# The reciprocal square roots of a two-layer transformer kernel: VectorE bit-trick polynomials replaced by ScalarE Sqrt with one Newton step

## What was changed

VectorE's nine operations become five: scale and eps, then (after ScalarE's Sqrt) a reciprocal, and three for one Newton step of 1/sqrt. ScalarE gets a Sqrt behind a wait for the variance at each of these places, and, in the row norms and the modulated norms, a Sqrt of one column ahead of their first wait.

```diff
--- before.py
+++ after.py
@@ -329,7 +329,7 @@
         s_part = [sem(f"s_part{i}") for i in range(4)]
         s_ident, s_iota, s_negcopy, s_slopes = [sem("s_" + n) for n in ("ident", "iota", "negcopy", "slopes")]
         s_ct, s_cols = sem("s_rows_turned"), sem("s_cols")
-        s_ss, s_rs, s_hn0, s_hn1 = [sem("s_" + n) for n in ("ss", "rstd", "hn0", "hn1")]
+        s_ss, s_var, s_sd, s_rs, s_hn0, s_hn1 = [sem("s_" + n) for n in ("ss", "var", "sd", "rstd", "hn0", "hn1")]
         s_tp, s_tH, s_tL = sem("s_turned"), sem("s_tH"), sem("s_tL")
         s_mtD = sem("s_modulated")
         s_hi, s_lo, s_use, s_half = sem("s_hi"), sem("s_lo"), sem("s_use"), sem("s_half")
@@ -814,11 +814,18 @@
                 for a in range(2):
                     copy(dst[:, a, :], ps[bs[a]][:, 0:dst.shape[2]], up=s_ev)
 
+            def root(var):
+                w = var.shape[1]
+                act.wait_ge(*C.next(s_var))
+                S(act_op, st[:, 168:168 + w], var, ACT.Sqrt, up=s_sd)
+
             def norm(dst, src, ss, ready, junk=None):
+                S(act_op, st[:, 250:251], ones[:, 0:1], ACT.Sqrt)
                 for a in range(2):
                     for sem_, n in ready[a]:
                         act.wait_ge(sem_, n)
                     S(act_op, (junk or dst)[:, a, :], src[:, a, :], ACT.Square, accum_out=ss[:, a:a + 1], up=s_ss)
+                root(ss)
                 act.wait_ge(*C.next(s_rs))
                 copy(dst[:, 1, :], src[:, 1, :], scale=ss[:, 1:2], up=s_hn1)
 
@@ -830,12 +837,13 @@
             def headnorm(src, n):
                 m = 2 if n <= 4 else 1
                 for a in range(0, 2, m):
-                    if s_hred.name in C.n:
+                    if a:
                         act.wait_ge(*C.now(s_hred))
                     q = sc[:, 0:64 * n * m].rearrange("p (a h d) -> p a h d", a=m, d=64)
                     S(act_op, q, src[:, a:a + m], ACT.Square, up=s_hsq)
                     C.next(s_hred)
                     yield
+                root(st[:, 128:128 + 2 * n])
                 yield
                 yield
 
@@ -887,11 +895,13 @@
                     begin(first["wo", j] + c, XF)
 
             def modulated(l, which, n, ready, hooks={}):
+                S(act_op, st[:, 250:251], ones[:, 0:1], ACT.Sqrt)
                 for f in range(8):
                     act.wait_ge(*ready(f))
                     if f >= 4:
                         act.wait_ge(s_sqd, 8 * n + f - 3)
                     S(act_op, sq(f), xT[:, f, :], ACT.Square, up=s_sq)
+                root(st[:, 24:26])
                 hooks.get(-1, lambda: None)()
                 for f in range(8):
                     act.wait_ge(s_mtD, 8 * n + f + 1)
@@ -975,7 +985,9 @@
             pipeline(8, (3, gla_values))
 
             def head_norm128():
-                yield from steps(3)
+                yield from steps(2)
+                root(st[:, 40:48])
+                yield
 
             def work_gla():
                 yield from head_norm128()
@@ -1183,23 +1195,15 @@
                 V(tt, wl, w, wh.bitcast(FP), ALU.subtract, up=s_lo)
                 ada(("f", i))
 
-
-
-            def root_parts(var, sums, n, y, q):
-                V(ts, var, sums, 1.0 / n, EPS, ALU.mult, ALU.add)
-                V(ts, y.bitcast(I32), var.bitcast(I32), -0.5, 1597463007.0, ALU.mult, ALU.add)
-                V(tt, q, y, y, ALU.mult)
-                V(tt, q, q, var, ALU.mult)
-                V(stt, out=q, in0=q, scalar=-10.0 / 3.0, in1=q, op0=ALU.add, op1=ALU.mult)
-                V(stt, out=y, in0=q, scalar=5.0, in1=y, op0=ALU.add, op1=ALU.mult)
-                V(stt, out=q, in0=y, scalar=-0.0263671875, in1=y, op0=ALU.mult, op1=ALU.mult)
-                V(tt, q, q, var, ALU.mult)
-
             def root(var, n, up=None):
                 w = var.shape[1]
                 y, q = st[:, 168:168 + w], st[:, 200:200 + w]
-                root_parts(var, var, n, y, q)
-                V(stt, out=var, in0=q, scalar=0.5625, in1=y, op0=ALU.add, op1=ALU.mult, up=up)
+                V(ts, var, var, 1.0 / n, EPS, ALU.mult, ALU.add, up=s_var)
+                dve.wait_ge(*C.next(s_sd))
+                V(dve.reciprocal, y, y)
+                V(stt, out=q, in0=y, scalar=-0.5, in1=y, op0=ALU.mult, op1=ALU.mult)
+                V(tt, q, q, var, ALU.mult)
+                V(stt, out=var, in0=q, scalar=1.5, in1=y, op0=ALU.add, op1=ALU.mult, up=up)
 
             def norm(dst, src, ss):
                 dve.wait_ge(*C.next(s_ss, 2))
@@ -1341,8 +1345,12 @@
                 tmp = lambda f: RRc[:, 256 * (f % 4):256 * (f % 4) + 256]
                 var, y, q = st[:, 24:26], st[:, 168:170], st[:, 200:202]
                 dve.wait_ge(s_sqd, 8 * n + 8)
-                root_parts(var, ps[6][:, 0:2], 1024, y, q)
-                V(stt, out=rb, in0=q.unsqueeze(2).to_broadcast([128, 2, 128]), scalar=0.5625,
+                V(ts, var, ps[6][:, 0:2], 1.0 / 1024, EPS, ALU.mult, ALU.add, up=s_var)
+                dve.wait_ge(*C.next(s_sd))
+                V(dve.reciprocal, y, y)
+                V(stt, out=q, in0=y, scalar=-0.5, in1=y, op0=ALU.mult, op1=ALU.mult)
+                V(tt, q, q, var, ALU.mult)
+                V(stt, out=rb, in0=q.unsqueeze(2).to_broadcast([128, 2, 128]), scalar=1.5,
                   in1=y.unsqueeze(2).to_broadcast([128, 2, 128]), op0=ALU.add, op1=ALU.mult, up=s_rb)
                 dve.wait_ge(s_rsb, n + 1)
```

## The program it belongs to

```python
def _rms_norm(x, g):
    xf = x.astype(jnp.float32)
    y = xf * lax.rsqrt(jnp.mean(xf * xf, axis=-1, keepdims=True) + NORM_EPS)
    return (y * g.astype(jnp.float32)).astype(x.dtype)
...
def second_block(...):
    cond = jax.nn.silu(c)
    for l in range(DEPTH_2):
        mod = cond @ ada_w[l] + ada_b[l]
        ...
        h = _rms_norm(x, norm_mix[l]) * (1.0 + sc1) + sh1
        ...
        x = x + g1 * (y @ w_out[l])
        h = _rms_norm(x, norm_ffn[l]) * (1.0 + sc2) + sh2
        x = x + g2 * _swiglu(h, ffn_gate[l], ffn_up[l], ffn_down[l])
    return x
```

## Baseline

| | |
|---|---|
| median of 3 runs (lowest, highest) | 1513.59 us (1512.44, 1515.07) |
| profiled execution, its own time | 1515.07 us |
| its span in the trace | 1513.3 us |
| mean granted TensorE clock | 0.87 |
| busy: PE, DVE, ACT | 1209.8 (80%), 615.8 (41%), 476.2 us (31%) |
| chain that ended last: PE, DMA, DVE, ACT | 56%, 22%, 12%, 6% of the span |
| ScalarE table loads | 10 |

### Profiler output for the unedited kernel

One profiled execution on the slowest core, in us unless ns is written; L12 is line 12 of the kernel. 1 busy time (PEld: TensorE's weight loads), 2 busy tenths in 40 slices (PEclk: granted clock), 3 DMA queues, 4 the chain that ended last, 5 costly groups with the idle time before them and its releaser, 6 DMA issues.

```text
span 1513.3 us, 19441 instructions
## 1 busy us (share of the span) xinstructions
PE 1209.8 (80%) x7691; PEld 882.4 (58%) x7691; DVE 615.8 (41%) x1239; ACT 476.2 (31%) x769; POOL 7.6 (1%) x54
## 2 busy tenths in 40 slices
PE   5879786775685666667898768999899778999998
PEld 4556364441342333324774338899798534999976
DVE  3472543110010010003835565655445455665543
ACT  4551530100000000002622244545334337564531
POOL 1000000000000000000000000000000000000000
PEclk9897887887888888877995688999999879999999
DMA  8441347999999999999463314855354543665520
GB/s 286 167 167 56 112 162 318 430 428 430 430 430 429 430 429 428 430 423 356 142 242 145 113 55 160 280 173 193 142 195 167 199 182 122 194 197 179 212 84 28
DMA packets 121728, 368.67 MB, mean 244 GB/s; under 512 B 9842, under 2 KB 56093, under 8 KB 110878
## 3 DMA queue, kind: packets, MB, share of 16 engines
q1 hardware_dynamic: 120556, 367.26, 63.3%
q10 hardware_dynamic: 1074, 0.08, 0.1%
HBM read 366.28 MB, written 1.05 MB: 243 GB/s over the span
## 4 chain that ended last, share of the span: by engine, by line
PE 56%; DMA 22%; DVE 12%; ACT 6%; issue 3%; SPq 1%; DVEq 0%; ACTq 0%
PE ps L1804 54%; DMA more<-in_w_gate_dram 7%; DMA more<-in_w_down_dram 7%; DMA more<-in_w_up_dram 6%; DVE st L32 2%; PE ps L1808 2%; DVE ring_r L32 2%; DVE R_c L32 2%; ACT X_c L32 1%; SPq L658 1%; DVE X_c L32 1%; DVE R_a L32 1%; ACT W_c_r L32 1%; ACT X_c_r L32 1%; DVE sc L32 1%
## 5 line engine op out<-in xcount | busy, mean ns | idle before, releaser
L1804 PE MATMUL ps<-hT_r,ring_r 128*128 128x256 f32 x864 | 243.2, 282 | 0.0
L1804 PE MATMUL ps<-ring,xg 128*32 128x512 f32 x640 | 138.6, 730 | 123.1 <-DMA more<-in_w_gate_dram 40.7
L1804 PEld LDWEIGHTS ps<-hT_r,ring_r 128*128 128x128 f32 x864 | 165.7, 192 | 0.0
L1804 PEld LDWEIGHTS ps<-ring,xg 128*32 128x32 f32 x640 | 34.9, 131 | 217.6 <-issue 217.6
L1804 PE MATMUL ps<-R_c_r,W_c_r 128*128 128x256 f32 x608 | 153.3, 284 | 3.3 <-DVE sc L32 3.3
L32 DVE TENSOR_TENSOR ring_r<-ring,W_c_r 128x1024 fp32r<-128x1024 f32 x94 | 115.2, 1225 | 94.3 <-ACT W_c_r L32 90.6
L32 DVE TENSOR_TENSOR ring_r<-ring,X_c_r 128x1024 fp32r<-128x1024 f32 x88 | 107.8, 1226 | 104.4 <-ACT X_c_r L32 101.3
L1804 PE MATMUL ps<-R_c_r,X_c_r 128*128 128x256 f32 x576 | 147.3, 284 | 0.0
L32 ACT ACTIVATE W_c_r<-ring 128x1024 fp32r<-128x1024 f32 x94 | 99.7, 1060 | 87.2 <-PE ps L1804 82.2
L32 ACT ACTIVATE X_c_r<-ring 128x1024 fp32r<-128x1024 f32 x88 | 93.3, 1061 | 96.2 <-PE ps L1804 79.7
L1804 PE MATMUL ps<-hT_r,X_c_r 128*128 128x256 f32 x416 | 118.5, 285 | 2.0 <-DVE R_c_r L32 1.8
(11 more groups left out here) (281 smaller groups left out, 1870.5 us busy)
## 6 DMA issues: line engine op xcount, KB each, us to landing
ring<-in_ada_w_dram SPq DMA_DIRECT2D x24, 2048.0 KB, 8.2
ring<-in_w_gate_dram SPq DMA_DIRECT2D x20, 2048.0 KB, 15.8
ring<-in_w_up_dram SPq DMA_DIRECT2D x20, 2048.0 KB, 19.9
ring<-in_w_down_dram SPq DMA_DIRECT2D x20, 2048.0 KB, 16.9
more<-in_w_up_dram SPq DMA_DIRECT2D x12, 2048.0 KB, 25.3
more<-in_w_gate_dram SPq DMA_DIRECT2D x12, 2048.0 KB, 24.2
more<-in_w_down_dram SPq DMA_DIRECT2D x12, 2048.0 KB, 23.7
ring<-in_ffn_gate_dram SPq DMA_DIRECT2D x22, 1024.0 KB, 5.5
```

The source lines that it names most:

```text
L1804: return pe.matmul(out, lhsT, rhs, start=start, stop=stop, skip_group_check=True)
```

## Forecast, written ahead of the run

Where normalizations gate TensorE, VectorE's small dependent operations were taken to set the time. Losses of 10.2 us minus gains of 6.1 gave about +4, partly hidden behind TensorE, so +3: 1517.0 us, range 1510.0 to 1524.0.

## On the chip

New time over old: 1.0073, so slower.

The changed kernel took 1524.9 us (median of 4 runs, 1524.26 to 1525.71) against 1514.15 us for the kernel before in the same comparison: a ratio of 1.0073, 95% interval 1.0055 to 1.009, about 11 us slower. The forecast was 1517.0 us with a range up to 1524.0: the direction held, the size did not. The profiled execution took 1523.92 us with a span of 1522.2 us, 8.9 us longer than the span of the kernel before; its mean granted clock was 0.864 against 0.87.

What follows compares the result with a forecast made beforehand.

Steps and rivals of the forecast that it cites:

- The norms beside the attentions: Norms at roots following Exp, Ln or Silu, bq among them: each turns 0.4 us gain into about 0.9 us loss.
- three returns to Exp: Inside the attentions ScalarE must load Exp again after the root: three loads of 1.28 us, 3.8 us lost.
- A table load at each root behind the wait for the variance: Roots after Exp, Ln or Silu: a 1.28 us load on the chain; six times 0.9 us, 5.4 us lost.
- Loads back to Exp for the conditioning vector and the router: At the conditioning vector and the router, Exp must be loaded again: perhaps 1 us lost.
- The gain per root: At norms with the table already there: 1.15 us against 1.57, 0.4 us gained each, twelve times, 4.8 us.
- The first table load ahead of the wait: At the start, the first table load moves ahead of the wait for x at 6.85: 1.3 us gained.
- The first attention: In the attentions, a load and the root are on the chain ending at TensorE's 158.24; returning to Exp costs 1.28 us.
- The other side: Attention and product stretches absorb nearly all loads, modulated and first norms keep their gains: 1509.5 us; chance of faster 0.18.

## Review

### Why the prediction was right in its direction and wrong in its size

The change made the kernel 0.73% slower (interval 0.55 to 0.9%), about 11 us, and the forecast had been +3 us. The main cause is three norms that run beside the attentions. There VectorE, working in its program's order, waits for a square root that stands in ScalarE's order behind a copy of a TensorE result and Exps. VectorE idled 4.60, 2.28 and 7.05 us there, and TensorE, which waits for what VectorE does next, lost 4.5, 2.85 and 4.35 us, 11.7 us in all. With VectorE's own nine operations put back at these three norms alone (and one wait of ScalarE at each head norm), the kernel took 0.9973 of the time of the kernel before, 0.27% faster, and TensorE lost 1.7 us at the three norms: about 10 of the 11.7 us come from the roots, and what the rest of the change gains was left.

- **The norms beside the attentions.** The forecast failed here: the term was mis-sized, for want of the wait that makes it. It charged 0.9 us net at the first and the second of these norms for a table load at the root, and 1.28 us for each of three returns to Exp in the attentions. The third norm, the dearest, was not among the norms charged and so stood with the head norms that gain 0.4 us. Even with all three returns laid to these norms that is 0.9 + 0.9 - 0.4 + 3.8 = 5.2 us; TensorE lost 11.7 us. The forecast counted operations and loads, and asked what happens when ScalarE waits for VectorE. The cost came from the other direction: VectorE waits until ScalarE's program gets to the root. With the Sqrt replaced by a copy that needs no table, VectorE still idled 3.36 us and 5.77 us at the first and third of these norms, and TensorE still lost 6.4 of the 8.85 us at these two; at the second norm, where VectorE's idle time fell from 2.28 to 0.99 us, the root's part of the loss went with the loads. With the variance and the Sqrt taken one step earlier the idle time was gone, TensorE lost nothing at the first and third of these norms and 1.3 us at the second, and the kernel took 0.9991 of the time of the kernel before (0.9964 to 1.0017). 25 of the 27 table loads stayed in that kernel, with both loads at the first and the second norm: there the loads cost time only where the root was late already.
- **A table load at each root behind the wait for the variance.** This step was wrong too, and overcharged. In the trace the load stands behind ScalarE's own last operation and ahead of the wait, so it runs while VectorE still sums. At the first head norm of the run the load began at 74.30 us, the variance was ready at 75.88 us and the root started at 75.92 us; TensorE stayed ahead there. The first head norm of the last layer, at 1183.7 us, which the forecast charged too, had no load at all: the modulated norm before it had left the Sqrt table in place.
- **Loads back to Exp for the conditioning vector and the router.** They were charged about 1 us and cost TensorE nothing: its lead was 2.66 us at 44.8 us and 3.17 us at 78.6 us, with the first of these loads at 51.93 us between them, and 3.37 and 3.36 us on either side of the second, at 222.69 us.
- **The gain per root.** It was forecast at 0.4 us and is 0.55 us: from the scale to the broadcast of the last modulated norm 1.57 us became 1.02 us, since the Sqrt of two columns took 0.20 us and not the 0.3 us estimated. The two semaphores, put at 0.05 us without a row, took 0.03 and 0.04 us. Under "What ACT_TABLE_LOAD costs" the Trainium skill's page "ScalarE: Activation LUTs" gives 186 ns + 0.833 ns per element for an activation with immediate operands, 188 ns for two columns; the trace agrees with 0.20 us.
- **The first table load ahead of the wait.** It was forecast at 1.3 us. The first transposes began at 12.08 instead of 13.58 us, 1.5 us earlier, the first root's own gain included, although x landed 0.4 us later. This step held.
- **The first attention.** Its norm for the gated linear attention got a load and a root onto the chain, as forecast; TensorE's lead fell from 2.77 to 1.43 us, 1.3 us instead of 2.2, and was 2.82 us again at 207 us.
- **The other side.** The forecast also named a time of 1509.5 us, by which the attentions and products absorb nearly all loads (its own terms, six gains of 0.4 us and one of 1.3 us off 1513.6 us, give 1509.9). The products did absorb them; the second to fourth attentions did not.

That the sign came out right is thus in part luck: charges for loads that cost TensorE nothing stood in for a part of the wait that the forecast did not have.

Each engine's own instruction stream, tied to others by semaphores alone, is what the Trainium skill's "Trainium Architecture — The Big Picture" describes under "Inside one NeuronCore"; the 4.60 us between variance and reciprocal, with ScalarE busy on other work or waiting for TensorE, are that rule in this trace.

What stays open: between the two profiled executions, 2.45 us of the 8.9 us lie outside both the first lead of 5.25 us and the three norms. In that remainder TensorE lost 3.4 us near 1290 us, where its granted clock was 0.51 over 10 us (1.2 GHz of 2.4), and 1.6 us near 1456 us (0.57 over 4 us); over the same matmuls of the kernel before it was 1.00. Other places gave some back. The trace of each of the three experiments has such a spell too, late in the run: 3.5 us with the old roots put back, 2.7 us with the copy, 2.6 us with the root one step earlier. The first of these kernels is faster than the kernel before all the same, so the clock isn't the main cause; whether the change brings it about was not settled. At the second of the three norms the loss with the old roots back was still 1.1 us, and part of its 2.85 us is thus not the root's. The times of the experiments and of the changed kernel come from two comparisons with the kernel before, which leaves some 4 us open in each of the differences.

### What to carry to other kernels

Before work moves from a busy engine to an idle one inside a chain, read the other engine's program at that place: the price is the time until its program gets there, and its waits for third engines count, which no sum of operation lengths shows. A round trip is cheap where the partner waits for nothing else (0.55 us gained at a modulated norm) and dear where it stands behind operations tied to TensorE (VectorE idle for 4.60 and 7.05 us). If it is needed, ask one step earlier and take the result one step later: the same operations, with 25 of the 27 table loads, then cost nothing measurable (0.9991 of the time of the kernel before, 0.9964 to 1.0017).

### What the runs showed of the hardware

A ScalarE table load did not wait for the semaphore that its function's operand needs: at 74.30 us it ran at once behind the previous operation, and the Sqrt followed the variance by 0.04 us. It comes late where something stands ahead of it in ScalarE's program: at the start of the kernel before a wait for x (load at 6.85 us), in the second attention a copy that waits for TensorE and two Exps (load at 801.04 us, the variance ready at 797.98 us). A switch of tables cost its 1.28 us and little else: at 801.04 us the load began 0.07 us after the operation before it ended, and the Sqrt started 0.02 us behind it. The Trainium skill's page "ScalarE: Activation LUTs" puts a drain of about 1.38 us on top, 2.66 us in all, under "What ACT_TABLE_LOAD costs"; at this place the trace shows no such drain, and the measurement decides.
